# Attention scores in a hybrid encoder layer: split products with 128 contraction rows become plain f32 products with 64

## What was changed

The scores are made of plain f32 operands: queries and keys are no longer split. Keys and queries lie in DRAM and in the strips with two heads over each other, an even one on partitions 0 to 63 and an odd one on 64 to 127, and each head has one matmul with 64 contraction rows instead of two with 128. The block of queries has 4 buffers instead of 2, and GpSimd makes it with one copy. The key strips are half as wide, so the last piece of the output weights has a place of its own. Cut to its core:

```diff
 def attention_in_stage: store_qk
-                wait_apart(sp, k_split, 4 * i + 4)
-                for odd in range(2):
-                    rows = slice(odd * NHD, (odd + 1) * NHD)
-                    for g in range(NH // GH):
-                        sp.dma_start(q_d[g, bass.ds(i, 1)].rearrange("i d (j x) n -> (i d) j x n", x=2)[:, :, odd],
-                                     turned[rows, 0, 2 * g:2 * g + 2]).then_inc(qk_stored, 16)
-                    for part in range(2):
-                        sp.dma_start(kT_d.rearrange("d (j x) t -> d j x t", x=2)
-                                     [part * NHD:(part + 1) * NHD, :, odd, tokens],
-                                     k_parts[rows, part].bitcast(F32)).then_inc(qk_stored, 16)
+                wait_apart(sp, qk_out, 4 * i + 4)
+                for g in range(NH // GH):
+                    sp.dma_start(q_d[g, bass.ds(i, 1)].rearrange("i d j n -> (i d) j n"),
+                                 turned[:, 0, 2 * g:2 * g + 2]).then_inc(qk_stored, 16)
+                sp.dma_start(kT_d[:, :, tokens], turned[:, 1]).then_inc(qk_stored, 16)
 ...
-            def split_k(t, par):
-                tokens = slice(par * P, (par + 1) * P)
-                dve.wait_ge(qk_out, 2 * t + 2)
-                nc.vector.tensor_copy(k_parts[:, 0, :, tokens], turned[:, 1, :, tokens]).then_inc(k_split, 1)
-                dve.wait_ge(k_split, 2 * t + 1)
-                nc.vector.tensor_tensor(k_parts[:, 1, :, tokens], turned[:, 1, :, tokens],
-                                        k_parts[:, 0, :, tokens].bitcast(F32), ALU.subtract).then_inc(k_split, 1)
 class Strips
-        self.q_block = self.place("q_block", [P, 2, 2, GH, P], F32R)
+        self.q_block = self.place("q_block", [P, 4, GH // 2, P])
-            k[half] = self.place(f"k_strip{half}", [P, GH, KR * W], F32R)
+            k[half] = self.place(f"k_strip{half}", [P, GH // 2, KR * W])
 load_qk
-        for copy in (slice(0, NHD), slice(NHD, P)):
-            sp.dma_start(self.q[half][copy].rearrange("p i h n -> p i (h n)"), ...
+        sp.dma_start(self.q[half][:].rearrange("p i h n -> p i (h n)"), ...
 attention_stage: place_q (GpSimd)
-            wait_apart(pool, scored, STEPS * b + GH * (u - 1))
+            wait_apart(pool, scored, STEPS * b + GH * (u - 3))
-            nc.gpsimd.tensor_copy(hi, src).then_inc(q_placed, 1)
-            wait_apart(pool, q_placed, 2 * (UNITS * b + u) + 1)
-            nc.gpsimd.tensor_tensor(lo, src, hi.bitcast(F32), ALU.subtract).then_inc(q_placed, 1)
+            nc.gpsimd.tensor_copy(q_block[:, u % 4].rearrange("p h (i y x) -> p i h y x", i=2, x=QC), src
+                                  ).then_inc(q_placed, 1)
 attention_stage: score (TensorE)
             for h in range(GH):
+                used = slice(h % 2 * NHD, (h % 2 + 1) * NHD)
                 at_least(pe, biased_made, STEPS * b + GH * (u - 1) + h + 1)
-                keys = k_strip[u // COLS % 2][:, h, :].rearrange("p (r w) -> p r w", w=W)
-                for part in range(2):
-                    last = nc.tensor.matmul(s_banks[h][:, 0:rows * width], q_block[:, u % 2, part, h, :],
-                                            keys[:, 0:rows, k0:k0 + width], start=(part == 0), stop=(part == 1))
-                last.then_inc(scored, 1)
+                keys = k_strip[u // COLS % 2][used, h // 2, :].rearrange("p (r w) -> p r w", w=W)
+                nc.tensor.matmul(s_banks[h][:, 0:rows * width], q_block[used, u % 4, h // 2, :],
+                                 keys[:, 0:rows, k0:k0 + width], start=True, stop=True).then_inc(scored, 1)
```

More of the change, by code:

```diff
@@ L69 @@
 RUN = 2 * P
-QK_STORES = 16 * (2 * NH // GH + 4)
+QK_STORES = 16 * (NH // GH + 1)
 VG_STORES = 16 * (NH // GH * ROWS + 1)
@@ L83 @@
 W_OUT_LOAD = [0, 0, 0, 0, 1, 1, 1, 2]
-TABLE_BYTES, Q_BYTES = 4 * sum(BIAS_SIZE), 4 * GH * QR * W
-Q_BLOCK_AT = TABLE_BYTES + Q_BYTES
-TABLE1_AT = Q_BLOCK_AT + 4 * 2 * 2 * GH * P
+TABLE_BYTES, Q_BYTES = 4 * sum(BIAS_SIZE), 4 * GH // 2 * QR * W
+Q_BLOCK_AT = TABLE_BYTES + 2 * Q_BYTES
+TABLE1_AT = Q_BLOCK_AT + 4 * 4 * 2 * (GH // 2) * P
 Q1_AT = TABLE1_AT + TABLE_BYTES
-K0_AT = Q1_AT + Q_BYTES + 4 * 2 * 4 * P
-LAST_W_AT = K0_AT + 2 * 8 * D
-K1_AT = K0_AT + 4 * (GH * KR * W + V_SLOTS * GW)
+K0_AT = Q1_AT + 2 * Q_BYTES + 4 * 2 * 4 * P
+K1_AT = K0_AT + 4 * (GH // 2 * KR * W + V_SLOTS * GW)
 def strip_shape(column, edge):
@@ L454, in attention_in_stage @@
         turned = sb("qkT", [P, 2, 4, 2 * P])
-        k_parts = sb("k_parts", [P, 2, 4, 2 * P], F32R)
         stat = sb("qk_stat", [P, 3, 2, NH])
@@ L466, in attention_in_stage @@
         qk_normed, qk_turned, qk_out = sem("qk_normed"), sem("qk_turned"), sem("qk_out")
-        vg_made, k_split = sem("vg_made"), sem("k_split")
+        vg_made = sem("vg_made")
         vg_stored, qk_stored = [sem("vg_stored0"), sem("vg_stored1")], sem("qk_stored")
@@ L697, in body @@
                     heads_out(i, t, par, 1)
-                    split_k(t, par)
             over_pairs(dve, body)
@@ L1136, in __init__ @@
         tables[0] = self.place("bias_table0", [P, sum(BIAS_SIZE)])
-        q[0] = self.place("q_strip0", [P, QR * W // RUN, GH, RUN])
-        self.q_block = self.place("q_block", [P, 2, 2, GH, P], F32R)
+        q[0] = self.place("q_strip0", [P, QR * W // RUN, GH // 2, RUN])
+        self.next_at = base + Q_BLOCK_AT
+        self.q_block = self.place("q_block", [P, 4, GH // 2, P])
+        self.next_at = base + TABLE1_AT
         tables[1] = self.place("bias_table1", [P, sum(BIAS_SIZE)])
-        q[1] = self.place("q_strip1", [P, QR * W // RUN, GH, RUN])
+        q[1] = self.place("q_strip1", [P, QR * W // RUN, GH // 2, RUN])
         self.probs_T = self.place("probs_T", [P, 2, 4, P])
+        self.next_at = base + K0_AT
         for half in range(2):
-            k[half] = self.place(f"k_strip{half}", [P, GH, KR * W], F32R)
+            k[half] = self.place(f"k_strip{half}", [P, GH // 2, KR * W])
             v[half] = self.place(f"v_strip{half}", [P, V_SLOTS, GW])
         self.tables, self.q, self.k, self.v = tables, q, k, v
-        assert self.next_at - base == K0_AT + 2 * 4 * (GH * KR * W + V_SLOTS * GW)
+        assert self.next_at - base == K0_AT + 2 * 4 * (GH // 2 * KR * W + V_SLOTS * GW)
         self.out = self.place("na_out", [P, 2, COLS, GW])
@@ L1164, in load_qk @@
         keys = rows * W
-        heads = slice(g * GH, (g + 1) * GH)
-        for copy in (slice(0, NHD), slice(NHD, P)):
[L1167 to L1170, removed]
+        heads = slice(g * GH // 2, (g + 1) * GH // 2)
+        sp.dma_start(self.q[half][:].rearrange("p i h n -> p i (h n)"),
+                     self.q_d[g].rearrange("i d h n -> d i (h n)")
+                     [:, bass.ds(run0, QR * W // RUN)]).then_inc(self.q_in[half], 16)
+        sp.dma_start(self.k[half][:, :, 0:keys],
                      self.kT_d[:, heads, bass.ds(k0 * W, keys)]).then_inc(self.k_in[half], 16)
@@ L1294, in _ @@
         wait_apart(sp, biased_made, STEPS * (BODIES - 1))
-        wait_apart(sp, q_placed, 2 * (UNITS * (BODIES - 1) + COLS))
+        wait_apart(sp, q_placed, UNITS * (BODIES - 1) + COLS)
         o.load_first_scans(sp)
@@ L1311, in place_q @@
             if n == 0:
-                wait_apart(pool, q_in[half], 32 * (b + 1))
-            wait_apart(pool, scored, STEPS * b + GH * (u - 1))
+                wait_apart(pool, q_in[half], 16 * (b + 1))
+            wait_apart(pool, scored, STEPS * b + GH * (u - 3))
             src = q_strip[half][:].rearrange("p i h (y x) -> p i h y x", x=W)[:, :, :, :, QC * n:QC * (n + 1)]
-            hi, lo = (q_block[:, u % 2, j].rearrange("p h (i y x) -> p i h y x", i=2, x=QC) for j in range(2))
-            nc.gpsimd.tensor_copy(hi, src).then_inc(q_placed, 1)
-            wait_apart(pool, q_placed, 2 * (UNITS * b + u) + 1)
-            nc.gpsimd.tensor_tensor(lo, src, hi.bitcast(F32), ALU.subtract).then_inc(q_placed, 1)
+            nc.gpsimd.tensor_copy(q_block[:, u % 4].rearrange("p h (i y x) -> p i h y x", i=2, x=QC), src
+                                  ).then_inc(q_placed, 1)
         def body(b):
@@ L1500, in score @@
         def score(b, u, edge):
-            pe.wait_ge(q_placed, 2 * (UNITS * b + u + 1))
+            pe.wait_ge(q_placed, UNITS * b + u + 1)
             if u % COLS == 0:
                 pe.wait_ge(k_in[u // COLS % 2], 16 * (b + u // UNITS + 1))
+            k0, width, rows = K0[u % COLS], WIDTH[KIND[u % COLS]], ER if edge else KR
             for h in range(GH):
+                used = slice(h % 2 * NHD, (h % 2 + 1) * NHD)
                 at_least(pe, biased_made, STEPS * b + GH * (u - 1) + h + 1)
-                keys = k_strip[u // COLS % 2][:, h, :].rearrange("p (r w) -> p r w", w=W)
-                k0, width, rows = K0[u % COLS], WIDTH[KIND[u % COLS]], ER if edge else KR
-                for part in range(2):
-                    last = nc.tensor.matmul(s_banks[h][:, 0:rows * width], q_block[:, u % 2, part, h, :],
```

(12 more changed lines are left out.)

## The computation

```python
qa = rms_norm(to_heads(qa, NA_HEADS), na_q_gain) * (NA_HEAD_DIM ** -0.5)
ka = rms_norm(to_heads(ka, NA_HEADS), na_k_gain)
...
def row_step(args):            # one row of a grid that is 64 tokens wide
    k_blk = k_rows[:, :, :, k_idx]          # up to 8 rows x 32 columns of keys round a block of 16 queries
    v_blk = v_rows[:, :, :, k_idx]
    q_b = q_r.reshape(B, H, n_blk, NA_QBLK, d)
    s = jnp.einsum('bhnqd,bhrnkd->bhnqrk', q_b, k_blk).astype(jnp.float32)
    s = s + bias[None]
    p = jax.nn.softmax(s.reshape(B, H, n_blk, NA_QBLK, kh * NA_KBLK), axis=-1).reshape(s.shape)
    o = jnp.einsum('bhnqrk,bhrnkd->bhnqd', p.astype(v.dtype), v_blk)
```

## Baseline

| what | value |
|---|---|
| time, median of 3 runs | 3059.91 us (3057.51 to 3063.84) |
| the profiled execution: its own time, its span | 3055.91 us, 3054.1 us |
| TensorE matmul busy, share of the span | 2993.9 us, 98% |
| VectorE, ScalarE, GpSimd busy | 48%, 29%, 19% |
| share of the score products (L1510) in the chain that ended last | 4% |
| HBM read, written | 306.83 MB, 191.00 MB |

### Its profile

How to read it: one execution, slowest core, us unless ns; L and a number is a source line. 1 busy time by engine, 2 the same in 40 slices (tenths; PEclk the granted TensorE clock), 3 DMA queues, 4 the chain that set the end, 5 groups by cost and what they waited for, 6 DMA issues and landing times.

```text
span 3054.1 us, 49903 instructions
## 1 busy us (share of the span) xinstructions
PE 2993.9 (98%) x16640; PEld 2482.4 (81%) x16640; DVE 1465.1 (48%) x3181; ACT 881.0 (29%) x1912; POOL 581.1 (19%) x632
## 2 busy tenths in 40 slices
PE   7999999999999999999999999999999989999999
PEld 3888888888887788888888888887888867888887
DVE  4333334333344433333333333335777767777775
ACT  3223223223223211111111111115787781111111
POOL 1111111111111470000000000002333333333331
PEclk9999999999999999999999999999999999999999
DMA  7444444444446752212222122219799865555554
GB/s 285 150 152 151 142 153 148 144 155 144 146 157 251 290 165 82 85 67 82 85 78 85 70 78 85 78 71 266 222 291 270 258 219 178 200 205 197 204 202 141
DMA packets 208764, 491.13 MB, mean 161 GB/s; under 512 B 23276, under 2 KB 85740, under 8 KB 204166
## 3 DMA queue, kind: packets, MB, share of 16 engines
q1 hardware_dynamic: 199399, 463.16, 45.5%
q0 software_dynamic: 9280, 26.91, 2.7%
HBM read 306.83 MB, written 191.00 MB: 163 GB/s over the span
## 4 chain that ended last, share of the span: by engine, by line
PE 63%; issue 1%; ACT 1%; DVE 1%; DMA 1%; SPq 0%; POOL 0%; DVEq 0%; ACTq 0%
PE proj L332 28%; PE t_bank L1800 7%; PE o_bank L1537 4%; PE t_bank L1520 4%; PE s_bank L1800 4%; PE o_bank L1800 4%; PE s_bank L1510 4%; PE r_kv L1071 2%; PE s_bank L1790 1%; PE r_so L1081 1%; PE r_so L1080 1%; PE r_so L1058 1%; PE s_bank L1782 1%; PE r_qkT L1050 1%; PE o_bank L1547 1%
## 5 line engine op out<-in xcount | busy, mean ns | idle before, releaser
L332 PE MATMUL proj<-w_att_hi,a_h_hi 128*128 128x512 f32 x2560 | 1022.8, 400 | 13.0 <-DVE a_h_lo L433 7.1
L332 PE MATMUL proj<-w_att_hi,a_h_lo 128*128 128x512 f32 x2560 | 1000.6, 391 | 0.0
L332 PE MATMUL proj<-w_att_lo,a_h_hi 128*128 128x512 f32 x2560 | 998.7, 390 | 0.0
L332 PEld LDWEIGHTS proj<-w_att_hi,a_h_hi 128*128 128x128 f32 x2560 | 482.3, 188 | 106.5 <-DVE a_h_lo L433 7.4
L332 PEld LDWEIGHTS proj<-w_att_hi,a_h_lo 128*128 128x128 f32 x2560 | 481.0, 188 | 102.6
L332 PEld LDWEIGHTS proj<-w_att_lo,a_h_hi 128*128 128x128 f32 x2560 | 482.5, 188 | 92.2
L1316 POOL CAST q_block<-q_strip 128x512 fp32r<-128x512 f32 x80 | 52.4, 655 | 1205.6 <-DMA q_strip<-q_d 958.9
L1354 ACT ACTIVATE probs<-biased,neg_max 128x360 f32<-128x360 f32 (+3 forms) x320 | 217.9, 682 | 76.7 <-DVE neg_max L1420 76.1
L564 POOL TENSOR_TENSOR qk_stat<-qk_stat,minus_half 128x8 f32<-128x8 f32 x80 | 131.2, 1640 | 526.3 <-DVE qk_stat L658 526.3
L972 DVE TENSOR_TENSOR weighted<-r_so,within 128x512 f32<-128x512 f32 x40 | 27.7, 691 | 397.9 <-PE r_so L1058 397.9
L920 ACT ACTIVATE raw<-proj 128x512 f32<-128x512 f32 x80 | 47.6, 597 | 444.4 <-PE proj L332 444.4
(11 more groups left out here) (162 smaller groups left out, 4386.3 us busy)
## 6 DMA issues: line engine op xcount, KB each, us to landing
k_strip<-kT_d SPq DMA_DIRECT2D x12, 1920.0 KB, 14.7
a_x<-in_x SPq DMA_DIRECT2D x40, 512.0 KB, 4.4
a_xT<-in_xT SPq DMA_DIRECT2D x40, 512.0 KB, 5.2
h_d<-a_h_hi SPq DMA_DIRECT2D x40, 512.0 KB, 2.7
h_d<-a_h_lo SPq DMA_DIRECT2D x40, 512.0 KB, 3.4
kT_d<-k_parts SPq DMA_DIRECT2D x80, 256.0 KB, 3.5
q_strip<-q_d SPq DMA_DIRECT2D x40, 512.0 KB, 6.9
o_x<-in_x SPq DMA_DIRECT2D x40, 512.0 KB, 4.4
```

What stands on the lines that cost most here:

```text
L332: last = self.nc.tensor.matmul(bank, h[:, par, k, :], w[:, n, k, :], start=(k == 0 and j == 0), stop=(k == KB - 1 and j == 2))
```

## On the chip

Slower: a run takes 0.52% more time than it did.

The changed kernel takes 3076.21 us (median of 5 runs, 3075.04 to 3077.39) against 3059.91 us (5 runs, 3057.51 to 3063.84). The ratio is 1.0052, 95% interval 1.0037 to 1.0067: 16.3 us slower. The profiled execution took 3076.21 us, its span is 3074.4 us. The profiled execution of the kernel before was 4 us faster than its median, so the two profiles lie 20.3 us apart and not 16.3.

The account below looks back on a forecast made before the run. TensorE was taken to bound the attention stage: score products rise from 114 to 135 us, 21 more, less some 4 us in waits and 1 us for the rest, giving 3076 us, between 3052 and 3094.

Parts of the forecast that it names:

- TensorE bounds the stage, and the rest of the change is worth about 1 us: Attention stage: TensorE busy throughout, so its score products decide; key split, GpSimd's second pass and key traffic given 1 us.
- The old products take 114 us in all units: Score products before: eight a unit, 1.78 us with 480 keys, 1.32 with 360; 114 us over 80 units.
- A plain f32 record costs 0.41 us with 480 columns and 0.31 with 360: New score products: two records a head, each priced from the retention scores' 0.11 us per 128 columns.
- Two halves work at once: Score products: row halves of TensorE's array overlap as the value products' halves do; without overlap the stage grows 95 us.
- Four heads take five steps, since the first and last record of a group run alone: Score groups after: 2.1 us with 480 keys, 1.6 with 360; 135 us over 80 units against 114, 21 more.
- Some 4 us vanish in waits that TensorE has for ScalarE: Attention stage, edge strips: some 4 us of the 21 us added vanish in TensorE's present waits for ScalarE.
- The other side, four full steps with no cost round them: Score groups: halves overlap fully, 1.65 us with 480 keys; scores fall about 5 us, time 3052 us; faster given 0.17.

## Afterwards

### Why the time was right and the step behind it was wrong

The kernel became slower by 16.3 us, and 3076.2 us is what was forecast; that the number came out so close was luck. The main cause is that the new score products use halves of TensorE's array while the transposes round them use all of it: each change to halves and back costs about 0.35 us, 28 us over 80 units, and the cheaper streaming gives back only 10. With half-array scores put into the old kernel alone, half of each head's contraction left out so that the array streams as much as before, it took 3085.4 us instead of 3060.1 (its median over 19 runs); with whole-array scores, each a sum over two heads, put into the changed kernel, it took 3058.8.

- *TensorE bounds the stage, and the rest of the change is worth about 1 us.* Right. With the scores on the whole array and the rest of the change kept, the time was 3058.8 us, the same as before within 0.2%.
- *The old products take 114 us in all units.* Right: eight records of 0.223, 0.163, 0.179 and 0.132 us, for 480, 360, 384 and 288 keys, add up to 113.9 us over 80 units.
- *A plain f32 record costs 0.41 us with 480 columns and 0.31 with 360.* Right: steps of 0.403 and 0.303 us.
- *Two halves work at once.* Right: records of two heads start together, and four heads take four steps.
- *Four heads take five steps, since the first and last record of a group run alone.* This is the step that failed. The value products take 0.81 us for twelve records and 1.02 for sixteen; take off 0.105 us for each two records and 0.18 is left over. The forecast read this as about one step that is as long as a record, though 0.18 is nearer two steps than one. In the scores there is no fifth step but a fixed cost, alike for four widths: with 480 keys the group took 1.81 us, not 2.1, and the rest of the loss showed beside it, in the transposes, which no longer run into the scores. (The value products have one width alone; the same subtraction in the score groups leaves 0.20 us at every width, so their 0.18 us is likely the same cost, which was not tested.) Five steps gave 21 us by the forecast, 19 by its own records (133 us and not 135), and 16 with the steps as measured (130 us); four steps and a fixed 0.35 us give 16 to 18. They are close because these widths lie where they cross: one more step is 0.24 to 0.40 us.
- *Some 4 us vanish in waits that TensorE has for ScalarE.* Not seen. Its four largest waits in the attention units, for ScalarE's and VectorE's copies and exponentials, add up to 18.7 us before and 18.1 after; those for the late copies of the probabilities grew from 9.0 to 11.3 us. The 4 us taken off here cancelled most of what the five steps were put too high.
- *The other side, four full steps with no cost round them.* Half of it came true: four steps, which stream in 104 us, 10 less than before (the forecast had 5, its own records give 8). The fixed cost turned a gain of 10 us in streaming into the loss.

### What to carry to other kernels

Two half-array products at once stream as much as one on the whole array (0.16 us with 360 columns in float32r, for a pair of half records and for a whole one), but price the change of form as well: here about 0.35 us for each stay on halves between whole-array work, as much as a step of 417 columns in plain f32 (0.35 of 0.4025 us, times 480). So four short matmuls among transposes do not pay for it. Here they save 0.09 to 0.17 us in streaming; an estimate from that is that a stay would have to be two to four times as long to break even, which was not run. To see such a cost, compare where the neighbouring groups start, not how long the changed group takes: with 480 keys the unit lost 0.17 us, and 0.15 of it stood in the transposes. And a constant that is read off groups of one width is not yet known to be constant or to grow; a second width decides.

### What the runs showed of the hardware

- Changing from whole to half arrays ends the overlap on both sides: weights for the next form were not loaded until the work in the last one was through (with 480 keys, 0.70 us without a load ahead of the transposes), and the cost was the same for all four widths, 288 to 480 columns, and for plain f32 and float32r. The Trainium skill, "TensorEngine Tiling (Array Packing)", section "Key Properties", says that changing the tiling mode, not just the tile, drains the engine. The traces fit that, with about 0.35 us for a change and its return. How that divides into drain, weight load and the rest was not measured.
- The records of two heads on different row halves start within 0.01 us of each other, although the program has both records of one head before those of the next. With 480 keys the signals that two heads are done come 0.04 us apart, behind the second step and not behind the first. The Trainium skill, "TensorE: Matmul & The Clock Gate", section "Why this matters for your kernels", says that products in distinct row groups run at the same time. The trace agrees.
- The first stage became lighter but the attention stage starts later: at 2087.4, 2087.8 and 2090.0 us in the three traces with the old first stage, at 2092.5, 2092.9 and 2093.2 in the three with the new one. The delay arises where the second stage begins: TensorE waits 2.6 us there for the new weights in the kernel before and 3.7 in the changed one. From 1005 to 1035 us the granted clock was 0.96 of full speed before and 0.89 after. It was at its lower level, 1.2 GHz (a granted share of 0.50), from 1003.9 to 1007.1 us before, and from 976.7 to 979.9 and from 1021.1 to 1027.7 after, each time behind a stretch in which TensorE had waited for part of the time. It did not show in the time of the kernel with whole-array scores, whose attention stage was 2.7 us shorter. Why it comes was not tested.
